# The samples' key and query products of a gated delta-rule mixer: from products with eight moving columns to zero-padded weights of 32 columns in two column groups

**Profiler page.** How to read it: one execution, slowest core, us unless ns; L and a number is a source line. 1 busy time by engine, 2 the same in 40 slices (tenths; PEclk the granted TensorE clock), 3 DMA queues, 4 the chain that set the end, 5 groups by cost and what they waited for, 6 DMA issues and landing times.

```text
span 2290.9 us, 35634 instructions
## 1 busy us (share of the span) xinstructions
PE 2064.5 (90%) x13480; PEld 1805.2 (79%) x13480; DVE 1046.5 (46%) x1944; ACT 688.0 (30%) x1374; POOL 187.2 (8%) x238
## 2 busy tenths in 40 slices
PE   4999978998799999997999879988299999999993
PEld 3777767887599999996778759876288989989782
DVE  2396345361333323332795543522273662836534
ACT  2101432231322212213102332312153552735432
POOL 1000003240000000001000022400100000000001
PEclk8999878799899999998998878999599999999996
DMA  7444279002122222222331200020456967869673
GB/s 289 163 173 165 107 305 415 4 1 79 46 93 91 86 71 78 97 70 103 134 136 50 74 1 1 1 77 2 177 199 217 332 216 256 292 223 327 207 245 127
DMA packets 87061, 328.09 MB, mean 143 GB/s; under 512 B 9666, under 2 KB 10274, under 8 KB 85634
## 3 DMA queue, kind: packets, MB, share of 16 engines
q1 hardware_dynamic: 78850, 295.17, 36.4%
q0 software_dynamic: 5120, 20.43, 2.4%
q10 hardware_dynamic: 2944, 10.49, 1.3%
HBM read 276.59 MB, written 49.46 MB: 142 GB/s over the span
## 4 chain that ended last, share of the span: by engine, by line
PE 85%; DVE 7%; DMA 3%; ACT 2%; issue 2%; POOL 1%; SPq 0%; ACTq 0%; DVEq 0%; POOLq 0%
PE PB L965 11%; PE PB L966 10%; PE PB L782 9%; PE PB L784 9%; PE PB L783 9%; PE PB L920 7%; PE PB L917 6%; PE PB L918 3%; PE PB L591 3%; PE PB L430 2%; PE PB L607 2%; PE PB L606 2%; PE PB L518 1%; PE PB L958 1%; PE PB L1016 1%
## 5 line engine op out<-in xcount | busy, mean ns | idle before, releaser
L965 PE MATMUL PB<-hT,ring 128*128 128x288 f32 x1024 | 342.3, 417 | 22.1 <-DVE hT L2037 12.2
L966 PE MATMUL PB<-hT,ring 128*128 128x288 f32 x1024 | 337.0, 411 | 0.0
L965 PEld LDWEIGHTS PB<-hT,ring 128*128 128x128 f32 x1024 | 195.5, 194 | 78.4 <-issue 19.6
L966 PEld LDWEIGHTS PB<-hT,ring 128*128 128x128 f32 x1024 | 198.1, 193 | 56.1
L782 PE MATMUL PB<-HH,VH 128*128 128x288 f32 x704 | 209.6, 298 | 17.5 <-DVE HL L1791 15.9
L917 PE MATMUL PB<-XX,UH 128*128 128x512 f32 (+3 forms) x704 | 212.9, 369 | 1.5 <-DVEq L1883 1.5
L783 PE MATMUL PB<-HL,VH 128*128 128x288 f32 x704 | 208.7, 296 | 0.0
L784 PE MATMUL PB<-HH,VL 128*128 128x288 f32 x704 | 208.0, 295 | 0.0
L918 PE MATMUL PB<-XX,UL 128*128 128x256 f32 (+3 forms) x704 | 181.5, 258 | 0.0
L782 PEld LDWEIGHTS PB<-HH,VH 128*128 128x128 f32 x704 | 133.0, 189 | 18.1 <-issue 18.1
L917 PEld LDWEIGHTS PB<-XX,UH 128*128 128x128 f32 x704 | 132.1, 188 | 12.6 <-DVEq L1883 1.7
(11 more groups left out here) (441 smaller groups left out, 3789.8 us busy)
## 6 DMA issues: line engine op xcount, KB each, us to landing
SS<-in_w_ada SPq DMA_DIRECT2D x88, 512.0 KB, 5.8
ring<-in_moe_gu SPq DMA_DIRECT2D x88, 512.0 KB, 4.6
RX<-in_moe_gu SPq DMA_DIRECT2D x88, 512.0 KB, 4.6
ring<-in_w_in SPq DMA_DIRECT2D x48, 512.0 KB, 3.5
ring<-in_ffn_gu SPq DMA_DIRECT2D x46, 512.0 KB, 3.5
RX<-in_moe_dn SPq DMA_DIRECT2D x44, 512.0 KB, 4.4
ring<-in_moe_dn SPq DMA_DIRECT2D x44, 512.0 KB, 4.5
moe_in<-CO SPq DMA_DIRECT2D x1, 15360.0 KB, 50.2
```

The lines of the kernel that those rows point to most:

```text
L965: mm(PM[b][:, 0:HN], w, hT[:, k, 0:HN], start=(k == 0), stop=(k == KD - 1))
L966: end = mm(PS[b][:, 0:HN], w, hT[:, k, HN:T], start=(k == 0), stop=(k == KD - 1))
```

**Old kernel.**

| what | value |
|---|---|
| median of three runs | 2285.8 us (2282.32 to 2288.32) |
| the profiled execution's own time | 2292.67 us |
| its span in the profile | 2290.9 us |
| mean granted clock of TensorE | 0.92 |
| PE busy | 2064.5 us, 90% |
| DVE, ACT, POOL busy | 1046.5, 688.0, 187.2 us |

**Reference program.**

```python
w = jnp.einsum('bhncs,bhnsd->bhncd', tinv, kb * jnp.exp(g)[..., None])
...
v_new = u_c - jnp.einsum('bhcd,bhde->bhce', w_c, s)
o_c = (jnp.einsum('bhcd,bhde->bhce', q_c * jnp.exp(g_c)[..., None], s)
       + jnp.einsum('bhcs,bhse->bhce', qk_c, v_new))
k_dec = k_c * jnp.exp(gl_c[..., None] - g_c)[..., None]
s = s * jnp.exp(gl_c)[..., None, None] + jnp.einsum('bhcd,bhce->bhde', k_dec, v_new)
...
o = rmsnorm(o, p['gdn_norm'][l]) * jax.nn.silu(z.reshape(bsz, t, N_GDN_HEADS, GDN_HEAD_DIM).astype(f32))
```

**Modification.** The samples' keys are laid into a buffer of zeros (`pad`, in the buffer `SQ`, which is free at that time): for each head, and for each half q and each r, 32 columns, of which 8 hold the tokens of sample 4q + r at the place r within the 32, and 24 are zero. Such 32 columns are now the weights, and the sample's state (128 columns) is the moving operand. Half q = 0 writes partitions 0 to 31 of the result (column group 0), q = 1 writes 32 to 63 (column group 1), and the four r add up in PSUM. The result has tokens on partitions, as for the prompt chunks. That is 32 products for each use (4 heads, 4 r, 2 q) of 32-column weights and 128 moving columns. The scaled queries go through the same buffer later. POOL fills it: one memset of 1024 columns, two strided copies of the keys, and later two strided products for the queries, where there was one product. The keys' product now stands whole in the fill of v = 2, the new values in v = 4 and the outputs in v = 5; v = 3 and v = 6 have no fill. The samples' norm goes the way of the prompt's chunks. So PE forms the queries' sums of squares by token for the samples too (four more products at L518), the transposes L681 and the sums L717 and L718 go, and four transposes of the outputs come in. Apart from that, PE no longer waits for POOL's second diagonal where it needs only the first, and POOL builds the first without waiting for DVE's last table.

The diff, cut to its core:

```diff
-        OC, SQO, DDS = [heads(pjs(2)), heads(pjs(3))], heads(pjs(4)), heads(pjs(4))
+        OC, SQO, DDS = [heads(pjs(2)), heads(pjs(3)), heads(RS[:, 0:512])], heads(pjs(4)), heads(pjs(4))
+
+
+        pad = SQ[:].rearrange("p i t -> p (i t)")
+        pad_lhs = lambda hh, q, r: pad[:, hh * 256 + q * P + r * 32:hh * 256 + q * P + (r + 1) * 32]
+        pad_in = lambda q: pad[:, q * P:q * P + H * 256].rearrange("p (h y) -> p h y", h=H)[:, :, 0:160].rearrange("p h (r x) -> p h r x", r=4)[:, :, :, 0:NS]
+        quarter = lambda ap, q: ap[:, :, q * 32:(q + 1) * 32].rearrange("p h (r s) -> p h r s", r=4)
         KDEC = [heads(a) for a in (wk(0), xlf[:, 0:512], pjs(7))]
...
         PCV = [heads(a) for a in (wk(6), wk(13), uaf[:, 0:512])]
-        KSC = heads(uaf[:, 542:798])
         halves = lambda ap: ap.rearrange("p (a h c) -> p a h c", a=2, h=2)
...
         MB = [VB[2], heads(xaf[:, 512:1024])]
-        SUM_SQ, SUM_V = SQ[:, :, 0:H * TS], RS[:, 0:H * TS]
         QE, OSUM, OVAR, OREC = [SM[:, i, :] for i in (10, 11, 0, 1)]
...
                 pe.wait_ge(S["l2_sq"], 2 * H * l + i + 1)
-                for n in range(NCH if i < H else NCH - 1):
+                for n in range(NCH):
                     tok, m, _ = chunk(n)
...
                 tok, m, _ = chunk(n)
-                pe.wait_ge(S["diag_ready"], prep(l, n))
+                pe.wait_ge(S["diag_ready"], 2 * prep(l, n) - 1)
                 pe.wait_ge(S["dd_min"], prep(l, n) - 1)
...
                     pe.wait_ge(S["dd_ready"], prep(l, n) - 1)
+                pe.wait_ge(S["diag_ready"], 2 * prep(l, n))
                 mm(PB[5][0:m, 0:H * m], ONES[0:m, 0:m], diag_b[0:m, :, 0:m], start=True, stop=True)
...
-                pe.wait_ge(S["on_fin"], 4 * l + n + 1)
+                m = chunk(n)[1]
+                pe.wait_ge(S["on_fin"], normed(l, n))
                 for hh in range(H):
-                    end = pe.transpose(bank4(5)[:, hh, :], OC[n % 2][:, hh, :], ident)
+                    end = pe.transpose(bank4(5, P, m)[:, hh, :], OC[buf(n)][0:m, hh, :], ident[0:m, 0:m])
                 end.then_inc(S["on_pe"], 1)
...
+            def sample_product(out, first):
+
+                for hh in range(H):
+                    for r in range(4):
+                        for q in range(2):
+                            end = mm(out[32 * q:32 * (q + 1), hh, :], pad_lhs(hh, q, r), SS[:, 4 * q + r, hh, :], start=(first and r == 0), stop=(r == 3),
+                                     skip_group_check=True, tile_position=(0, 32 * q))
+                return end
+
             def fill_first(v):
...
-                if v in (2, 3):
-                    if v == 2:
-                        pe.wait_ge(S["ss_in"], 32 * (l + 1))
-                    for hh in (2 * v - 4, 2 * v - 3):
-                        for b in range(NB):
-                            end = mm(bank4(1, P, TS)[:, hh, b * NS:(b + 1) * NS], SS[:, b, hh, :], QC[:, H + hh, TP + b * NS:TP + (b + 1) * NS],
-                                     start=True, stop=True)
-                    if v == 3:
-                        end.then_inc(S["ks_pe"], 1)
+                if v == 2:
+                    pe.wait_ge(S["ss_in"], 32 * (l + 1))
+                    pe.wait_ge(S["pad_ready"], 4 * l + 2)
+                    sample_product(bank4(1, TS), True).then_inc(S["ks_pe"], 1)
                 if v == 4:
-                    pe.wait_ge(S["ks_copied"], l + 1)
-                    for hh in range(H):
-                        end = pe.transpose(bank4(5, TS)[:, hh, :], KSC[:, hh, :], ident)
-                    end.then_inc(S["ks_tr"], 1)
-                if v == 5:
                     t_final(4, SLEVELS - 1)
...
                     new_v(4)
-                if v == 6:
+                if v == 5:
                     pe.wait_ge(S["vn_copied"], scan(l, 4))
-                    pe.wait_ge(S["qg_ready"], qscaled(l, 4))
+                    pe.wait_ge(S["pad_ready"], 4 * (l + 1))
                     for hh in range(H):
-                        o = bank4(3, P, TS)[:, hh, :]
-                        mm(o, PCV[2][0:TS, hh, :], QD[2][0:TS, hh, :], start=True, stop=False, skip_group_check=True)
-                        for b in range(NB):
-                            end = mm(o[:, b * NS:(b + 1) * NS], SS[:, b, hh, :], QG[2][:, hh, b * NS:(b + 1) * NS],
-                                     start=False, stop=True, skip_group_check=True)
-                    end.then_inc(S["o_pe"], 1)
+                        mm(bank4(3, TS)[:, hh, :], QD[2][0:TS, hh, :], PCV[2][0:TS, hh, :], start=(hh == 0), stop=False, skip_group_check=True)
+                    sample_product(bank4(3, TS), False).then_inc(S["o_pe"], 1)
...
                 if v == 4:
-                    pe.wait_ge(S["on_sq"], normed(l, 4))
                     pe.wait_ge(S["yb_ready"], normed(l, 1))
-                    mm(PB[5][:, 0:H * TS], ONES[:], SUM_SQ[:, 0], start=True, stop=False)
-                    mm(PB[5][:, 0:H * TS], ONES[:], SUM_SQ[:, 1], start=False, stop=True).then_inc(S["on_pe"], 1)
+                    back_to_features(4)
...
             fn(QE[:, 0:16], PB[1][:, 20:36], ACT.Identity, scale=EPS * P, bias=EPSC[:, 1:2])
+            fn(QE[0:TS, 16:20], PB[1][0:TS, 36:40], ACT.Identity, scale=EPS * P, bias=EPSC[0:TS, 1:2])
             fn(SM[:, 13, 0:16], PB[1][:, 0:16], ACT.Sqrt, bias=EPSC[:, 0:1]).then_inc(S["small_exp2"], 1)
...
                 act.wait_ge(S["o_pe"], scan(l, n))
+                m = chunk(n)[1]
                 if n == 4:
-                    fn(hT[:, 2:2 + H, TP:T], bank4(3, P, TS), ACT.Copy).then_inc(S["o_copied"], 1)
-                    return
-                if n >= 2:
+                    act.wait_ge(S["yc_ready"], 2 * (l + 1))
+                elif n >= 2:
...
                             copy_powers(n, v)
-                    if g == 0 and v == 4:
-                        act.wait_ge(S["ks_pe"], stated(l, 4))
-                        fn(KSC, bank4(1, P, TS), ACT.Copy).then_inc(S["ks_copied"], 1)
+                    if g == 0 and v == 5:
+                        copy_v(4)
                     if g == 0 and v == 6:
-                        copy_v(4)
+                        copy_o(4)
                     if g == 1 and v == 0:
...
                     if g == 1 and v == 1:
-                        root_of(0)
-                        root_of(1)
-                    if g == 1 and v in (2, 3):
-                        normal(v - 2)
...
                 m = chunk(n)[1]
-                if n == 4:
-                    dve.wait_ge(S["ks_tr"], l + 1)
-                else:
-                    dve.wait_ge(S["ks_pe"], stated(l, n))
+                dve.wait_ge(S["ks_pe"], stated(l, n))
                 for hh in range(H):
                     v = VB[buf(n)][0:m, hh, :]
-                    ins = dve.scalar_tensor_tensor(v, bank4(5 if n == 4 else 1, m)[:, hh, :], SM[0:m, 15, n * H + hh:n * H + hh + 1], v, ALU.mult, ALU.add)
+                    ins = dve.scalar_tensor_tensor(v, bank4(1, m)[:, hh, :], SM[0:m, 15, n * H + hh:n * H + hh + 1], v, ALU.mult, ALU.add)
                 ins.then_inc(S["r_ready"], 1)
...
                         pool.wait_ge(S["mat_pe"], prep(l, n) - 1)
-                    then(pool.tensor_tensor(diag_g[0:m, :, 0:m], rows(tri if n < 4 else btri), col(3), ALU.mult))
+                    pool.tensor_tensor(diag_g[0:m, :, 0:m], rows(tri if n < 4 else btri), col(3), ALU.mult).then_inc(S["diag_ready"], 1)
+                    if n == 0:
+                        pool.wait_ge(S["rk_ready"], l + 1)
                     pool.tensor_tensor(diag_b[0:m, :, 0:m], rows(ident[:, 0:m]), col(14), ALU.mult).then_inc(S["diag_ready"], 1)
...
                     pool.wait_ge(S["eg_ready"], qscaled(l, n))
+                    if n == 4:
+                        pool.wait_ge(S["ks_pe"], stated(l, 4))
+                        for q in range(2):
+                            pool.tensor_tensor(pad_in(q), quarter(QC[:, 0:H, TP:T], q), quarter(QG[2], q), ALU.mult).then_inc(S["pad_ready"], 1)
+                        pool.sem_inc(S["qg_ready"], 1)
+                        return
                     qg = QG[buf(n)][:, :, 0:m]
...
                     pool.tensor_scalar(MB[b % 2][0:TS], KDEC[2][0:TS], bm[:, b:b + 1], None, ALU.mult).then_inc(S["sm_mask"], 1)
-                pool.wait_ge(S["rk_ready"], l + 1)
+                pool.wait_ge(S["small_ready"], 4 * l + 2)
                 for n in GROUPS[0]:
                     diagonals(n)
+                pool.wait_ge(S["l2_pe"], 2 * H * (l + 1))
+                pool.memset(pad[:, 0:H * 256], 0.0).then_inc(S["pool_own"], 1)
+                own[0] += 1
+                pool.wait_ge(S["pool_own"], own[0])
+                for q in range(2):
+                    pool.tensor_copy(pad_in(q), quarter(QC[:, H:2 * H, TP:T], q)).then_inc(S["pad_ready"], 1)
                 for g, grp in enumerate(GROUPS):
...
                             diagonals(2)
-                        if g == 0 and v == 3:
```

(3 more changed lines are left out.)

85 lines of the change are left out of this document (39 added, 46 removed).

**Effect.** Run time went down by 1.7%.

The kernel after takes 2246.18 us (median of four runs, 2245.12 to 2252.45), the kernel before 2285.76 in the same comparison: a ratio of 0.983, 95% interval 0.9813 to 0.9848. That is 39.6 us faster; 2245 was forecast. The profiled execution is the slowest of the four, 2252.45 us with a span of 2250.3. Between the profiled executions the span shrank by 40.6 us.

What follows compares the result with a forecast made beforehand. PE, busy 90% of the span, was taken as the bound. The terms 41.4 + 1.1 − 0.3 − 1.1 = 41.1 us, off the 2285.8 us median, gave 2244.7, forecast 2245 us, range 2238 to 2252 (70%).

Steps and rivals of the forecast that it cites:

- The bound: Whole kernel: PE, busy 90% of the span, sets the time, so work it drops is gained unless something it awaits becomes late.
- The product, 3.6 us: Keys' or queries' product with the states: two alternating column groups side by side, 3.6 us, bounds 1.7 and 7.1 us.
- The doubt from three tiles' speedup: New products: by the skill's 2.38 for three tiles, two give some 1.6; product 4.4 us, kernel 2248 us.
- The clock: Both new products and what follows: granted clock stays at 1.00; called the least certain step.
- Rivals A: New products: the clock falls in them too; kernel 2260 us if midway, 2267 if low throughout; chance 13%.
- B: New products: the two column groups don't overlap, at the full clock; 3.5 us more each, kernel 2259 us; chance 10%.
- C: New products: no overlap and the lower clock together; 14.7 us each, kernel 2297 us, slower than before; chance 3%.
- The stretch: Keys' product to second half of chunk 0's outputs: 34.6 us a layer, gaining 22.3 + 19.1 = 41.4 us.
- rival D: Levels that lost their fill: PE waits some tenths to 1 us in each; kernel 2246 to 2250, inside the forecast's 70%.
- The samples' norm: L717 and L718, 0.97 us, give way to four transposes, 0.43: 0.5 us gained a layer, 1.1 together.
- Ahead of the first group: L518's extra work nearly cancels the earlier diagonals: 0.3 us lost together; POOL's padding slowing DVE's weights costs 1.1 more.
- The sum: Whole kernel: 41.4 + 1.1 − 0.3 − 1.1 = 41.1 us gained.

Runs made afterwards that it cites:

- the first experiment: Kernel after with the padded product's two inner loops exchanged, so four products of one column group follow each other within a head: 2246.83 us, ratio to before 0.982.

**Why the prediction was right, step by step.**

- **The bound.** PE was the bound and stayed it; 37.5 us less of its work became a span 40.6 us shorter.
- **The product, 3.6 us.** Measured 3.62 for the keys and 3.61 for the queries. The mechanism, 0.109 us a record in each group and the groups side by side, is shown by 7.11 us in one group. The reason I gave for the middle of the range, the alternation of q, was worth 0.64 us within a head and 3.1 when the halves are wholly apart; it isn't a condition, as the first experiment's expectation had made it. The doubt from three tiles' speedup (4.4 us) didn't come in: 7.11/3.62 is 1.96.
- **The clock.** Expected at 1.00 in both products and behind them, which was called the least certain step: 1.00 in each window. One reading of the prediction is wrong: before the clock fell PE had not been "at work without a pause". The row ahead of the product, at 386.62, carries 0.48 us of idle, and over the levels ahead PE was busy 21.02 of 23.99 us. It doesn't carry the argument, since the kernel before with 128 moving columns has the same 0.48 us ahead of a product that keeps the clock. That it fell before because of what PE did in these products is shown by the kernel before with 128 moving columns in them, in which it stays at 1.00. Rivals A, B and C fell with these rows.
- **The stretch.** 34.6 us worked out, 34.77 and 34.78 measured; 41.4 gained by the sum, 41.0 in fact. Levels 5.98 each, outputs 4.5 against 4.63, what follows 3.1 against 3.08.
- **Waits in the levels (rival D).** None in levels 3 and 4: 5.98 us is level 5's old time. Level 6 has 0.16 us of idle behind DVE in both kernels (in rows that the earlier trace rows leaves out).
- **The samples' norm.** Four transposes took 0.34 us where 0.43 was put; gained 0.6 a layer and not 0.5.
- **Ahead of the first group, 0.3 us lost, and 1.1 to contention.** The net was small, but a gain, and not from the terms given. From L522 to ScalarE's first operation behind the sums it took 14.75 us against 13.37 in layer 0 and 16.79 against 14.51 in layer 1: 1.4 and 2.3 longer, where 1.5 was called an upper value. The padding cost DVE nothing, so the 1.1 fell: the memset only writes, and the two copies ran beside operations with one input from SBUF. The diagonals returned more than the 1.6 given, since they also ended a collision that already stood in the kernel before: its DVE needed 1.93 us (2.22 in layer 1) for the four operations that now take 1.14. In layer 0 the first L1649 came 39.5 us behind the sums of squares' start instead of 41.5, 2.0 earlier; in layer 1 42.9 in both. The levels behind it then took 25.9 us instead of 24.0 in layer 0, with the granted clock at 0.74 and not 0.82 over them. So the keys' product starts 65.4 us behind L522 where it was 65.5 (layer 1: 66.5 and 67.05). That loss isn't the change's alone: with the same code up to there two of the other runs have 24.1 us for the levels, and two 25.9 and 26.0. The windows, before and after:

```profile
362.97:386.96 23.99, 21.02 (x148) 17.42 (x149) 11.96 (x24) 4.15 (x12) 11.64 (x11) 0.82 1.02 420
```

```profile
362.81:388.74 25.93, 22.96 (x149) 19.51 (x149) 11.95 (x24) 4.14 (x12) 10.99 (x10) 0.74 1.02 420
```

- **The sum.** 41.1 us predicted, 39.6 by the medians, 40.2 between the profiled executions and 40.6 between their spans. The stretch and the norm give 41.0 + 1.3 and the part ahead 0.6, 42.9 together. Of the 2.3 us that the span lacks, 1.9 lie upstream of the change in layer 0: the gates' products, the same code, took 11.60 us before and 13.46 after, as the clock fell earlier in them. That is the execution and not the kernel: in the four other runs with the same code they took 10.7 to 11.8 us. The stretch was right by its mechanism, but that the total came within 1.5 us is in part luck: the part ahead came out 2.0 us better than given, and the execution took 1.9 back.

**What to carry to other kernels.**

Ask of every stream of small products at which clock it runs and what runs behind it, before asking how to make it smaller: moving 128 columns instead of 8 changed neither the products' number nor their price at the full clock, and was worth 26 us here. Products with weights of 32 columns cost what the busiest column group costs, the number of its records times 0.109 us with 128 moving columns and 0.032 with 8; between these nothing was measured. Deal them evenly over the groups and let the order alternate, or keep runs of one group short. And when an operation of GpSimd is moved, look at which VectorE operation it lay beside, both where it was and where it goes.

**What was not expected of the hardware.**

- By my reading of the starts, PE passed about three waiting records of a busy column group to start one of a free group: 4.26 us for blocks of 8, 6.70 for blocks of 32, 3.62 alternating, 7.11 in one group.
- Behind full-width weights a record started every 0.111 or 0.112 us at the full clock, whether 8, 64 or 128 columns moved.
- The clock stood at 0.56 with PE busy all the time and 64 moving columns of ones, and at 1.00 with 64 in the gates and, in layer 0, with 128 of ones.
- A record of 32-column weights and 8 moving columns held its group for 0.032 us.
